# Two layers on eight cores: the first layer's scores for two groups in a run, in four banks, with a ring of two banks for its evictions

## The edit

The score step is split in two: `qk` (TensorE) and `ex` (ScalarE's exponential and VectorE's product). `qk` is done for two groups in a run, the even one into pS and the odd one into banks 2 and 3 of pD; two groups wait for their product with V instead of one, and `ex` gets a fourth slot. Dense items of the first layer go round banks 0 and 1 of pD alone; the ring is four again for the last output items of the first layer and for the second layer. To make room in SBUF, `atts` and `gaS` (sample rows) move into other tiles, for which the load of `gpost` waits longer. Beside this, steps are placed anew: the start (transposes, V of tile 1 ahead of k of tile 0), the q projections of tile 1 (now in round 0), the casts and loads of the output weights `wo` in round 0, and the scaling of the second layer's weights `ws`, now one or two pieces after an item each, `v` and `out` in single pieces too; the early steps of the second layer wait for fewer signals.

```diff
@@ plan
-            banks.fill(("S", r, hp, j), "S")
-            step("qk", r, hp, j)
+            if n % 2 == 0:
+                for g, areas in ((groups[n], ("S",)), (groups[n + 1], (2, 3))):
+                    banks.fill(("S", r) + g, *areas)
+                    step("qk", r, *g)
+            step("ex", r, hp, j)
...
-                if pending:
+                if len(pending) > 1:
                     pv(*pending.pop(0))
-            goal = total * (n + 1) / spread - 0.2
-            if r + 1 == NMT:
-                goal = max(goal, min(2.1 * (n + 1), 12 * 1.73))
+            goal = total * (n + 1) / spread + (1.6 if r + 1 == NMT else -0.2)
...
-            if pending:
+            if len(pending) > 1 or n == 0 and pending:
                 pv(*pending.pop(0))
...
     step("mend")
+    banks.size = 4
@@ build_nc
-        B = Banks(marks, 4)
+        B = Banks(marks, 2)
...
-                ex = sb("ex", [128, 3, 2, 512], BF16, st0)
+                ex = sb("ex", [128, 4, 2, 512], BF16, st0)
...
+            def scores(g):
+                return pS[:] if B.area[(0, ("S",) + g)] == ("S",) else pD[:, 2:4, :]
@@ plan: round 0, and the second layer's weights in the last round
-    pieces = [[("call", ("wo", kc)) for kc in (4, 5, 6, 7)]] + ...
+    pieces = [[("call", ("wo", kc)) for kc in (4, 5, 6, 7, 0, 1)]] + ...
...
-            wq = [("call", ("ws", "q", kc)) for kc in range(8)]
-            wo = [("call", ("ws", "o", kc)) for kc in range(8)]
...
+            ws = iter([("call", ("ws", kind, kc)) for kind in ("q", "o", "z") for kc in range(8)])
...
+            line = items[:2] + go + items[2:] + [("call", ("wl", "o"), ("wl", "z"))] + outs + mixes + [("mend0",), ("call", ("wl", "v"))] + go + kq + kq + go + kq + kq
@@ plan: after the first layer's last groups, and the second layer's start
-                for kc in (2 * j, 2 * j + 1):
-                    if item[2] == 1:
-                        order.append((1, ("ws", "z", kc)))
+                order.append((1, ("ws", "v", 2 * j + item[2])))
...
-    put(("ws", "v"))
...
     for s in chunk(1):
         if s[0] not in ("k", "S"):
             put(s)
+        if s[0] in ("v", "o", "z", "upd") and kc < 8:
+            put(("ws", "out", kc))
+            kc += 1
@@ plan: the start
+    turned(4)
     dense(("s_cpool",))
+    turned(5)
+    dense(("V", 1, 0))
+    dense(("V", 1, 1))
     step("wu", "k")
-    turned(4)
-    dense(("k", 0, 0))
-    turned(5)
-    dense(("k", 0, 1))
...
```

More of the change, by code:

```diff
@@ L200, in dense @@
             after(1, "s_mul")
-            after(1, "s_gp")
         elif kind == "s_pv":
             after(1, "s_nrm")
+            after(1, "s_gp")
         if kind in ("gp", "ga"):
@@ L218, in plan @@
     casts = [("call", ("wc", kind, kc)) for kind in W1_KINDS for kc in range(8)]
-    pieces = [[("call", ("wo", kc)) for kc in (4, 5, 6, 7)]] + [casts[10 * n:10 * n + 10] for n in range(5)] + [[], []]
+    pieces = [[("call", ("wo", kc)) for kc in (4, 5, 6, 7, 0, 1)]] + [casts[10 * n:10 * n + 10] for n in range(5)] + [[], []]
     def outs_of(m, j):
@@ L237, in round_items @@
         if r == 0:
[L238 to L244, removed]
+            q, u, gp = ([(kind, 1, c) for c in range(4)] for kind in ("q", "u", "gp"))
+            items = items[2:] + [("s_tok", "ga"), ("call", ("sq", 8), ("xq", "s"), ("xq", 0))] + q[:1] + u[:1] + mixes[:1] + [("s_qk", 0)] + q[1:2] + u[1:2]
+            items += [("call", ("sq", 9), ("h", 8), ("ld", 10), ("hT", 8))] + mixes[1:2] + [("s_qk", 1)] + q[2:3] + u[2:3] + mixes[2:3] + u[3:] + mixes[3:]
+            items += [("call", ("sums", 1), ("h", 9), ("ld", 11), ("hT", 9)), ("s_pv",)] + q[3:] + gp[:1] + [("s_mix",), ("call", ("sq", 10))]
+            items = spread_pieces(r, items)
+            items += gp[1:2] + [("call", ("wo", 2), ("wo", 3))] + gp[2:] + [("call", ("sq", 11))]
+            return items
         if r == NMT - 1:
@@ L248, in round_items @@
             outs = [("out", 4 * r - 4 + j, hf) for j in range(4) for hf in range(2)]
-            wq = [("call", ("ws", "q", kc)) for kc in range(8)]
-            wo = [("call", ("ws", "o", kc)) for kc in range(8)]
[L251 to L255, removed]
+            ws = iter([("call", ("ws", kind, kc)) for kind in ("q", "o", "z") for kc in range(8)])
+            outs[4:4] = [("call", ("xq", 4 * r - 2))]
+            outs[7:7] = [("call", ("xq", 4 * r - 1))]
+            line = items[:2] + go + items[2:] + [("call", ("wl", "o"), ("wl", "z"))] + outs + mixes + [("mend0",), ("call", ("wl", "v"))] + go + kq + kq + go + kq + kq
+            items = []
+            for x in line:
+                items.append(x)
+                if x[0] in ("ga", "out") or x == kq[0]:
+                    items += [next(ws), next(ws)] if x == kq[0] or x[0] == "out" and x[1] == 4 * r - 1 else [next(ws)]
+            items += list(ws)
             return items
@@ L266, in round_items @@
         g = 4 * m
-        items.append(("call", ("hT", g), ("hT", g + 1)))
         if r == 1:
-            items += [("out", "s", 0), ("out", "s", 1)]
+            items += nxt["V"][:2] + [("out", "s", 0), ("out", "s", 1)]
+            nxt["V"] = nxt["V"][2:]
+        else:
+            items.append(("call", ("hT", g), ("hT", g + 1)))
         items += outs_of(r - 1, 0)
@@ L340, in plan @@
     dense(("s_tok", "V"))
+    turned(4)
     dense(("s_cpool",))
+    turned(5)
+    dense(("V", 1, 0))
+    dense(("V", 1, 1))
     step("wu", "k")
-    turned(4)
-    dense(("k", 0, 0))
-    turned(5)
-    dense(("k", 0, 1))
     step("sq", 6)
-    dense(("k", 0, 2))
     step("h", 6)
     step("ld", 8)
-    dense(("k", 0, 3))
     step("sq", 7)
-    dense(("s_feat", "k"))
-    turned(6)
     step("h", 7)
     step("ld", 9)
+    for c in range(4):
+        dense(("k", 0, c))
+    turned(6)
+    dense(("s_feat", "k"))
+    turned(7)
     dense(("s_tok", "kt"))
[L358 to L361, removed]
+    dense(("V", 1, 2))
+    dense(("V", 1, 3))
     step("w0r")
@@ L372, in plan @@
     dense(("s_feat", "q"))
-    for c in range(4):
-        dense(("q", 1, c))
     step("wu", "gp")
@@ L591, in l1_order @@
     yield
-    put(("early",))
     put(("sq", 3))
     yield
+    put(("early",))
+    yield
+    for s in (("k", 0, 0), ("k", 0, 1)):
+        put(s)
+        yield
     put(("h", 3))
@@ L598, in l1_order @@
     yield
-    for s in (("k", 0, 0), ("k", 0, 1), ("q", 0, 0), ("q", 0, 1)):
+    for s in (("q", 0, 0), ("q", 0, 1)):
         put(s)
@@ L633, in l1_order @@
     put(("z", 0, 1))
+    kc = 0
     for s in chunk(1):
@@ L636, in l1_order @@
             put(s)
+        if s[0] in ("v", "o", "z", "upd") and kc < 8:
+            put(("ws", "out", kc))
+            kc += 1
     for n in range(2, len(CHUNKS) - 1):
         for s in chunk(n):
-            if n == 2 and s[0] == "out" and s[2] == 0:
-                put(("ws", "out"))
             put(s)
@@ L788, in layer0 @@
                 hTs = sb("hTs", [128, 8, NS], BF16, st0)
-                atts = sb("atts", [NS, 512], BF16, st0)
-                gaS = sb("gaS", [NS, 512], BF16, st0)
                 qT = sb("qT", [128, 2, 4, 512], BF16, st0)
@@ L819, in layer0 @@
             xsf = w3f[0:NS, 3072:4096]
+            gaS = gpost_t[0:NS, 640:896].bitcast(BF16)
+            atts = ysb[0:NS, 0:256].bitcast(BF16)
             ES = gpost_t[:, 0:640].bitcast(BF16)
@@ L823, in layer0 @@
             gs_all = [(m, hp, j) for m in range(NMT) for hp, j in groups_of(m)]
-            ex_slot = {k: n % 3 for n, k in enumerate(gs_all)}
-            ex_prev = {k: gs_all[n - 3] if n >= 3 else None for n, k in enumerate(gs_all)}
+            ex_slot = {k: n % 4 for n, k in enumerate(gs_all)}
+            ex_prev = {k: gs_all[n - 4] if n >= 4 else None for n, k in enumerate(gs_all)}
             def w0(kind):
@@ L935, in step @@
                                 r0 = 64 * hh
-                                i = e.matmul(out=pS[:, hh, i0 * 128:i1 * 128], lhsT=kR[r0:r0 + 64, hp, blk, :],
+                                i = e.matmul(out=scores(s[1:])[:, hh, i0 * 128:i1 * 128], lhsT=kR[r0:r0 + 64, hp, blk, :],
                                              rhs=qT[r0:r0 + 64, m % 2, hp, i0 * 128:i1 * 128], start=True, stop=True)
@@ L1106, in step @@
                         from_bank(s, ostg[0:15, 0, :], bank(s)[0:15, :])
-                    elif kind == "qk":
+                    elif kind == "ex":
                         m, hp, j = s[1:]
@@ L1112, in step @@
                             q.wait_ge(*S["pe_pv"].at(ex_prev[s[1:]]))
-                        else:
+                        elif b < 3:
                             q.wait_ge(*S["d_o%d" % b].at(("v_s", "k_s", "pool_s")[b]))
                         c0 = parts(m, j)[0][1] * 128
-                        e.activation(out=ex[:, b, :, c0:512], in_=pS[:, :, c0:512], func=AF.Exp, scale=0.125).then_inc(*S["a_exp"].tick(s[1:]))
```

(15 more changed lines are left out.)

## The computation

```python
proj = h @ w_in                                    # h: 4096 x 1024
u, q, k, v, g_pool, g_att = split(proj, 6 x 512)
pool_out = multi_scale_pool(u) * scale             # windows 2, 4, 8, 16, then a 128 x 128 mix per group
s = q k^T * 64**-0.5 + bias; p = softmax(s)        # 8 heads of 64; chunks of 64, band of 8 chunks to the left
mixed = concat([pool_out * silu(g_pool), (p @ v) * silu(g_att)])
x = x + rmsnorm(mixed @ w_out)
```

## Where the time went without the edit

| | |
|---|---|
| time, three runs | 1541.77, 1625.92, 1674.25 us (median 1625.92) |
| the profiled execution | 1531.71 us, slowest core's span 1530.2 us |
| spans of the 8 cores in it | 1520.0 to 1530.2 us, mean granted TensorE clock 0.975 to 0.979 |
| TensorE matmul | 1434.3 us busy, 94% of the span |
| VectorE | 925.0 us, 60% |
| ScalarE | 828.3 us, 54% |
| GpSimd | 293.7 us, 19% |
| DMA | 183.32 MB, 120 GB/s |
| chain that ended last | 80% TensorE, 5% VectorE, 4% DMA, 4% issue, 3% ScalarE |

### Its profile

One profiled execution on the slowest core, in us unless ns is written; L12 is line 12 of the kernel. 1 busy time (PEld: TensorE's weight loads), 2 busy tenths in 40 slices (PEclk: granted clock), 3 DMA queues, 4 the chain that ended last, 5 costly groups with the idle time before them and its releaser, 6 DMA issues.

```text
span 1530.2 us, 32377 instructions; the slowest of 8 cores (1520.0 to 1530.2 us)
## 1 busy us (share of the span) xinstructions
PE 1434.3 (94%) x10207; PEld 767.7 (50%) x10207; DVE 925.0 (60%) x2132; ACT 828.3 (54%) x1431; POOL 293.7 (19%) x551
## 2 busy tenths in 40 slices
PE   4999799999999999788899999999999999999995
PEld 2444344444444444345455555555556565554552
DVE  3446465656655556655665756666666666566664
ACT  4445465656565756455455645555546455464443
POOL 3133132414141303121011111111111111100101
PEclk9998999999999999898999999999999999999998
DMA  9914848484956467564434343443434233431223
GB/s 207 187 28 81 178 106 200 88 193 91 209 107 163 104 193 228 176 196 135 92 101 111 84 105 84 104 96 92 104 98 102 76 98 91 92 97 58 62 65 111
DMA packets 202296, 183.32 MB, mean 120 GB/s; under 512 B 156365, under 2 KB 167909, under 8 KB 201362
## 3 DMA queue, kind: packets, MB, share of 16 engines
q1 hardware_dynamic: 181986, 146.44, 36.9%
q0 software_dynamic: 20144, 34.81, 13.0%
HBM read 128.82 MB, written 50.79 MB: 117 GB/s over the span
## 4 chain that ended last, share of the span: by engine, by line
PE 80%; DVE 5%; DMA 4%; issue 4%; ACT 3%; POOL 1%; SPq 1%; DVEq 0%; ACTq 0%; POOLq 0%
PE pD L1747 29%; PE pD L873 14%; PE pD L1757 8%; PE pD L881 7%; PE pD L1726 5%; PE pD L888 4%; PE pS L936 3%; PE pN L1802 2%; PE pN L950 2%; PE pS L1789 2%; DMA W<-h 1%; ACT ex L1116 1%; PE pD L1737 1%; PE pD L1779 1%; PE pS L1794 1%
## 5 line engine op out<-in xcount | busy, mean ns | idle before, releaser
L1747 PE MATMUL pD<-W,hTa 128*128 128x512 bf16 x1152 | 269.2, 383 | 7.4 <-DVE W L1971 6.7
L1747 PE MATMUL pD<-W,hTb 128*128 128x512 bf16 (+1 forms) x960 | 221.2, 379 | 0.0
L873 PE MATMUL pD<-W 128*128 128x512 bf16 x896 | 207.5, 381 | 2.5 <-DVE W L1280 2.1
L1344 DVE TENSOR_TENSOR ex<-ex,E 128x512 bf16<-128x512 bf16 (+2 forms) x156 | 84.6, 543 | 175.6 <-ACT ex L1116 175.5
L1116 ACT ACTIVATE ex<-pS 128x1024 bf16<-128x1024 f32 (+3 forms) x156 | 154.3, 989 | 49.1 <-PE pS L936 46.3
L1747 PEld LDWEIGHTS pD<-W,hTa 128*128 128x128 bf16 x1152 | 112.0, 99 | 130.5 <-issue 14.1
L1747 PEld LDWEIGHTS pD<-W,hTb 128*128 128x128 bf16 (+1 forms) x960 | 91.5, 98 | 100.6 <-issue 1.9
L2129 DVE SCALAR_TENSOR_TENSOR Cf<-Cf,gsb,pN 128x257 f32<-128x257 f32 x256 | 112.0, 479 | 40.0 <-PE pN L1802 38.4
L873 PEld LDWEIGHTS pD<-W 128*128 128x128 bf16 x896 | 84.0, 98 | 103.5 <-issue 13.2
L1757 PE MATMUL pD<-W,outT 128*128 128x512 bf16 (+1 forms) x528 | 128.0, 387 | 5.1 <-DVE W L1971 4.2
L1941 ACT ACTIVATE junk<-pD 128x512 bf16<-128x512 f32 (+1 forms) x66 | 39.4, 597 | 167.3 <-PE pD L1757 166.1
(11 more groups left out here) (209 smaller groups left out, 2314.9 us busy)
## 6 DMA issues: line engine op xcount, KB each, us to landing
xq<-xp SPq DMA_DIRECT2D x32, 512.0 KB, 5.4
x1d<-xq SPq DMA_DIRECT2D x32, 512.0 KB, 4.9
xr<-x1d SPq DMA_DIRECT2D x32, 512.0 KB, 4.4
xq<-x1d SPq DMA_DIRECT2D x32, 512.0 KB, 4.7
yp<-xq SPq DMA_DIRECT2D x32, 512.0 KB, 2.7
xr<-xp SPq DMA_DIRECT2D x30, 512.0 KB, 5.1
w1b<-w1in POOLq DMA_DIRECT2D x48, 256.0 KB, 4.6
W<-w1b POOLq DMA_DIRECT2D x6, 2048.0 KB, 10.0
```

Source lines behind the costliest of these rows:

```text
L873: i = e.matmul(out=out, lhsT=w[:, kc, c * 128:(c + 1) * 128], rhs=rhs[:, kc, :], start=kc == 0, stop=kc == 7)
L1344: e.tensor_tensor(out=x, in0=x, in1=t, op=ALU.mult).then_inc(*S["v_PT"].tick(s[1:]))
L1747: i = e.matmul(out=ring(s)[0:nt, :], lhsT=hT1(c)[:, kc, 0:nt], rhs=w[:, kc, :], start=kc == 0, stop=kc == 7)
```

## Measured

New time over old: 1.0598, so slower.

The changed kernel is slower: it stands at 1.0598 times the kernel before, 95% interval 1.051 to 1.0687. That is 1638.01, 1639.71 and 1641.04 us against 1541.77 and 1552.29 us, 93 us on a mean of 1547. (The medians of all runs, 1658.81 against 1589.11 us, hold some in which one die had a lower granted clock; the ratio leaves those out.) The profiled executions, 1638.01 against 1531.71 us, lie 106.3 us apart, as the one of the kernel before was faster than the two just named; the forecast started from it. The forecast was 1529 us within 1495 to 1562.

What follows compares the result with a forecast made beforehand. TensorE, busy 94% of the span, was taken to bound the kernel. About 34 us gained, against 28 us of two-reader and 4 us of one-reader bank waits, netted about 2 us gained: 1529 us, range 1495 to 1562.

Steps and rivals of the forecast that it cites:

- the average wait: First layer: about 112 items read by two engines wait 0.25 us each for their bank, 28 us on TensorE's path.
- one place of the trace: Output stretch: ScalarE takes a bank at 458.38, VectorE frees it at 461.24; with two banks, a 0.7 us wait.
- case for a slower kernel: First layer: VectorE's fixed order makes nearly every two-engine item wait 0.7 us, 78 us; 1575 us; slower by over 2%: 0.17.
- Items that one engine reads: First layer's ring of two: items with one reader lose 4 us more in all.
- TensorE bounds the kernel: Whole kernel: TensorE is busy 94% of the span and holds 80% of the chain; only its idle time can be won.
- the score waits go: Scores waiting for the previous group's exponential, 14.3 us in 13 waits: nearly all of this goes.
- The gain of the steps placed anew: Waits for first-layer output weights and second-layer scaled weights: 10 of 18 us gained; the start may give 2.
- the pairs: Scores two groups in a run: nearly all 14.3 us of score waits go, and 78 pairs may save 8 us.
- one crossing less between matmul shapes: Going over to the scores and back: a pair in a run may save about 0.1 us, 8 us over 78 pairs.

## Afterwards

### Why the prediction was wrong

The main cause is the ring of two banks for the first layer's evictions. On the kernel before, cutting the ring from four banks to two and changing nothing else took 1660.99 us against 1538.15. With all of the change but the pairs of scores, a ring of two stood at 1.0731 of the time before and a ring of four at 0.9894: the two banks cost 8.4 points, 129 us. The pairs, for which they were given up, brought some 1.3 points (20 us, but 6 to 35 by the intervals), and the rest of the change 1.1 points (16 us). These three make up the 6.0 points measured; they must, since they are differences between the same few kernels, so the sum is a ledger and no check of its own.

The step that failed is the average wait. The forecast said that about 112 items which two engines read one after the other would wait 0.25 us each, 28 us in all, "since some find their bank free". TensorE waited 97.1 us for these reads, about 0.83 us on each of some 117 items (58 output halves and 59 gates in the first layer's rounds of the kernel before). Some did find their bank free: there were 71 waits. But those lasted 1.4 us each, twice the 0.7 us that the forecast had read from one place of the trace and then averaged down. Even its case for a slower kernel, 0.7 us for nearly every item and 1575 us in all, was too mild; that case lay outside the range, and so did the measured 1638.

What was left out is where VectorE's read stands in its own order. The program puts the read of item k behind the steps of item k + 1. With four banks that costs next to nothing (1.8 us of these waits in the kernel before). With two, item k + 2 needs the bank of item k. Where item k + 1 is itself read by VectorE, as a V block is, VectorE first stands idle until TensorE has finished k + 1, copies it for 0.69 us, and only then reads k for 0.68 us. At one such place TensorE idled 1.54 us, and matmul and eviction took turns instead of overlapping; over the rounds VectorE's idle time before copies of V blocks went from 11.6 to 43.6 us. The product of a group of scores stands ahead of the read in the same manner, and itself waits for a 1.0 us exponential. The residual of a block of rows, 1.28 us, can stand ahead of it too.

Placing VectorE's reads of gates, output halves and `mix` items directly behind their own item, with the ring still at two, took the kernel from 1.0598 to 1.0248 (with the residual step moved so that the rows stay apart) and the waits on the reads of output halves (`ysb`) and gates (`gpT`, `ga`) from 97.1 to 20.8 us. So this order makes 3.5 of the 6.0 points, 54 us. It is less than half of the 8.4 points that the two banks cost, and the rest was not split further. In that kernel TensorE's waits in the first layer's rounds still came to 82.6 us, against 34.9 with a ring of four and single scores; among them are 8.9 us for `att` (attention's output, which empties a bank of pN), 7.8 for the banks of `mix` items (`mixedT`), 5.6 for those of V blocks and 10.0 for loads of the transposed input.

The bare length of two reads in a row is the smaller part of these waits, as only 20.8 us are left where the order is out of the way. ScalarE's and VectorE's reads of one output bank stand one behind the other in the trace: the square ran from 431.03 to 431.63 us, the sum that goes with it ended at 431.72, and VectorE's product began at 431.89. The Trainium skill, in "PSUM — Partial Sum Buffer", section "PSUM bank collisions raise a hardware error", says that two engines must not be at one bank and quadrant at the same time, two reads included; the kernel keeps to this.

The forecast did name VectorE's fixed order as its strongest way to a slower kernel, but gave that 0.17. The place it read spoke for more: the bank was free 2.9 us after ScalarE took it up (458.38 to 461.24), and the item two further on would have wanted it after 2.1 us.

Two smaller terms were missing or too small. Items that one engine reads were to lose 4 us; the waits for `kR` that appeared are 2.8 us, but those for `mixedT` rose from 1.0 to 10.3 us. And TensorE's busy time in the rounds rose by 13.4 us, for which the forecast had nothing.

What held: that TensorE bounds the kernel, so idle time is what counts (busy 1434.3 and 1439.7 us over the whole span). That the score waits go: 14.3 to 2.7 us. The gain of the steps placed anew: 12 us forecast, 16 measured (0.9894, interval 0.9846 to 0.9943) for all of the change but pairs and ring. For the pairs 22 us were forecast and 20 measured, but this agreement is partly luck. The measurement is uncertain by some 14 us, and the score waits of 14.3 us were to be most of the gain, while with single scores and all else of the change they were 8.2 us in a ring of four and 3.6 in a ring of two, so little was left for the pairs to remove. About 8 us are estimated, from the 0.1 us saved on each of 78 pairs, for one crossing less between matmul shapes, and the remainder was not found.

### What to carry to other kernels

Before banks are taken from a ring, list for each kind of item when its last reader ends and what stands ahead of that reader in its engine's own order; a read that the program defers behind the next item takes the overlap from a ring of two wherever the reader has to wait for that next item too. Here TensorE waited 97.1 us for such reads, and 20.8 us with them placed behind their own item. Such a deferral hardly shows as long as the ring is deep (1.8 us with four banks), so it must be read from the order of the program or the timeline. Here the second pair of score banks was worth some 20 us and the two banks it took cost 129; the ring cut to two and nothing else took 1660.99 us against 1538.15, which by itself would have told.

The Trainium skill, in "Perfetto Trace Analysis", section "Optimizing Tensor Performance", under "Matmuls", advises rotating independent groups through different banks, so that evicting one overlaps the matmuls of the next. The runs agree, and show that the depth of the ring counts: 1538.15 us with four banks, 1557.33 to 1563.04 with three and 1660.99 with two.

### What the runs showed of the hardware

Idle time did not come alone. With the ring cut to two and nothing else changed, TensorE's busy time rose by 27 us for the same 10207 matmuls, and its granted clock over the first layer's rounds was 0.93 where the kernel before had 0.96. Over the 8 cores of the profiled executions the mean was 0.977 in the kernel before (1531.71 us), 0.974 in the changed one (1638.01), 0.968 with the ring of two alone (1660.99) and 0.966 with the ring of two and single scores in the changed kernel (1657.31). The kernels with more idle time have the lower clock, though not in strict order; that the one caused the other was not tested by itself.

Two score groups in a run cost less than two apart: 0.23 us for the first and 0.31 us for the second with the way back to dense matmuls, against 0.32 us each when alone.
